# Down projection of a two-block network: a third of its depth as seven half-width block products

### Which function is being tuned?

```python
def _conv_glu_mlp(x, w_up, conv_w, w_down):
    hdn = jnp.einsum('bsd,df->bsf', x, w_up)
    hdn = _causal_dwconv(hdn, conv_w)
    g, u = jnp.split(hdn, 2, axis=-1)
    return jnp.einsum('bsf,fd->bsd', jax.nn.silu(g) * u, w_down)   # (512 x 2816) @ (2816 x 1024)

def first_block(x, ...):
    ...
    n2 = _rms_norm(h, mlp_norm_w[l])
    h = h + _conv_glu_mlp(n2, w_up[l], mlp_conv_w[l], w_down[l])
    return _rms_norm(h, final_norm_w)

# second_block (pre-norm, attention and pooling, convolution mixer) follows on its result
```

### What does the change do?

The first 8 of the 22 depth tiles are taken out of the ordinary order and computed last for each pair of output tiles, by Strassen's scheme in Winograd's form: weights of 1024 x 256 are cut into 2 x 2 blocks of 512 x 128, the operand of 1024 x 512 into 2 x 2 blocks of 512 x 256, and seven products of 512 x 128 by 512 x 256 replace eight. Each product is one half of the rings (four weight blocks, 12 matmuls), with 256 tokens where an ordinary matmul has 512. A pair of output tiles thus has 15 halves where it had 12, and 84 matmuls of 256 tokens where it had 48 of 512. VectorE makes four sums of the operand's blocks once (their hi part on ScalarE, the lo part on VectorE) and four sums of the weight blocks for each pair; four products go to PSUM banks of their own, from which VectorE adds combinations into `res`; three accumulate onto the ordinary part. The loads of the raw slots follow the new order of groups. Everything behind the down projection is renumbered (not shown).

```diff
-U1, U2, U3, U4, U5, U6, U7, U8 = 0, 32, 40, 84, 108, 126, 134, 158
+U1, U2, U3, U4, U5, U6, U7, U8 = 0, 32, 40, 84, 114, 132, 140, 164
+DOWN_HALVES = 15
+DOWN_GROUPS = 12
...
 def split_when_free(p):
+    if p == U5 // 2:
+        return 2 * U5 - 7
...
+        XS2 = at("x_sums2", [P, 4, 2, 256], F32R, 32768 + 24576)
+        XS3 = at("x_sums3", [P, 4, 2, 256], F32R, AR + 28672)
+        XS4 = at("x_sums4", [P, 4, 2, 256], F32R, AR + 36864)
+        XSUM = (ACTS[:, 0:4, :, 256:512], XS2[:, :, :, :], XS3[:, :, :, :], XS4[:, :, :, :])
+        WSUM = at("w_sums", [P, 2, 4, P], F32, AR + 45056)
+        XF = at("x_sums_f", [P, 5, 4, 256], F32, 32768)
+        YSUM = at("y_sums", [P, 2, 256], F32, AR + 26624)
...  SyncE
-            with sp.Fori(0, 2) as i:
-                for j in range(6):
-                    sp.wait_ge(w_lo, i * 24 + 4 * (U4 // 2 + j - 1))
-                    g = j % 3
-                    pair(0, j % 2, w_down, i * 512 + 256 * (j // 3), r0=g * D, n=8 if g < 2 else 6)
+            for q in range(DOWN_GROUPS):
+                j, g = q // 3, (1, 2, 0)[q % 3]
+                if q < 2:
+                    sp.wait_ge(w_lo, 2 * U4 - 4 + 4 * q)
+                else:
+                    sp.wait_ge(w_lo, 2 * U4 + DOWN_HALVES * ((q - 2) // 3) + (4, 8, 15)[(q - 2) % 3])
+                pair(0, q % 2, w_down, j * 256, r0=g * D, n=8 if g < 2 else 6)
...  weights of a half
+                if g < 2:
+                    return r[:, kn * (i % 2):kn * (i % 2) + kn, (i // 2) * P:(i // 2) * P + P]
+                return (r[:, 0:4, 0:P], WSUM[:, 1, :, :], WSUM[:, 0, :, :], r[:, 0:4, P:2 * P],
+                        r[:, 4:8, 0:P], WSUM[:, 0, :, :], r[:, 4:8, P:2 * P])[i]
...  ScalarE
+                    j, g, q = d
+                    if g == 2 and q in (1, 2, 3, 5):
+                        act.wait_ge(wsum_ready, 4 * j + (0, 2, 2, 3, 0, 4)[q])
+                    r = U4 // 2 + 3 * j + g
+                    act.wait_ge(raw_in[r % 2], 16 * loads_of_group(r))
+                    act.wait_ge(half_done, n - 3)
+                    nc.scalar.activation(ring_half(WH, n), raw_half(n), ACT.Copy).then_inc(w_hi, 1)
+                    return
...
+            def x_sum_hi(i):
+
+                act.wait_ge(xsum_f, (1, 2, 2, 3)[i])
+                nc.scalar.activation(XSUM[i][:, :, 0, :], XF[:, (1, 4, 2, 0)[i], :, :], ACT.Copy) \
+                    .then_inc(xsum_hi, 1)
+
+            x_sums_at = {8: (0, 1), 10: (2,), 12: (3,)}
+            for n in range(2 * U4 + 3, 2 * U5 + 1):
+                r = n - 2 * U4
+                if r >= DOWN_HALVES and r % DOWN_HALVES == 3:
+                    k = 2 * (r // DOWN_HALVES) - 2
                     from_down(k)
                     from_down(k + 1)
+                for i in x_sums_at.get(r, ()):
+                    x_sum_hi(i)
+                split_hi(n)
...  VectorE
+            def x_quarter(out, k0, t0):
+
+                hi, lo = (f32(ACTS[:, k0:k0 + 4, q, t0:t0 + 256]) for q in range(2))
+                step(v.tensor_tensor(out, hi, lo, ADD))
+
+            def x_sum_lo(i):
+
+                dve.wait_ge(xsum_hi, i + 1)
+                v.tensor_tensor(XSUM[i][:, :, 1, :], XF[:, (1, 4, 2, 0)[i], :, :], f32(XSUM[i][:, :, 0, :]), SUB) \
+                    .then_inc(xsum_lo, 1)
+
+            def w_sums(j):
+
+                g = 3 * j + 2
+                dve.wait_ge(raw_in[g % 2], 16 * loads_of_group(U4 // 2 + g))
+                if j > 0:
+                    dve.wait_ge(w_lo, 2 * U4 + DOWN_HALVES * j)
+                w11, w12, w21, w22 = (RAW[:, g % 2, k0:k0 + 4, c0:c0 + P] for c0 in (0, P) for k0 in (0, 4))
+                v.tensor_tensor(WSUM[:, 0, :, :], w21, w22, ADD).then_inc(wsum_ready, 1)
+                dve.wait_ge(wsum_ready, 4 * j + 1)
+                v.tensor_tensor(WSUM[:, 1, :, :], WSUM[:, 0, :, :], w11, SUB).then_inc(wsum_ready, 1)
+                v.tensor_tensor(w21, w11, w21, SUB).then_inc(wsum_ready, 1)
+
+            def last_w_sum(j):
+
+                g = 3 * j + 2
+                dve.wait_ge(w_lo, 2 * U4 + DOWN_HALVES * j + 11)
+                dve.wait_ge(wsum_ready, 4 * j + 3)
+                v.tensor_tensor(WSUM[:, 0, :, :], RAW[:, g % 2, 4:8, 0:P], WSUM[:, 1, :, :], SUB) \
+                    .then_inc(wsum_ready, 1)
+
+            def part_sums(j):
+
+                p1, p6, p5, p7 = (PS[:, b, 0:256] for b in (4, 5, 6, 7))
+                u, z = YSUM[:, 0, :], YSUM[:, 1, :]
+                r0, r1 = RES[:, 2 * j, :], RES[:, 2 * j + 1, :]
+                dve.wait_ge(half_done, 2 * U4 + DOWN_HALVES * j + 9)
+                step(v.tensor_copy(u, p1))
+                v.tensor_tensor(r0[:, 0:256], p1, r0[:, 0:256], ADD)
+                last_w_sum(j)
...
+            x_quarter(XF[:, 0, :, :], 0, 0)
...
+            x_sum_lo(0)
+            x_sum_lo(1)
+            w_sums(0)
+            x_quarter(XF[:, 0, :, :], 4, 0)
+            v.tensor_tensor(XF[:, 0, :, :], XF[:, 0, :, :], XF[:, 4, :, :], SUB).then_inc(xsum_f, 1)
+            x_sum_lo(2)
+            x_sum_lo(3)
+            part_sums(0)
             for k in range(KT):
-                tile_done(U4 + 6 * (k // 2) + 4 + k % 2)
+                dve.wait_ge(half_done, 2 * U4 + DOWN_HALVES * (k // 2) + 14 + k % 2)
...
+                if k % 2 == 1 and k < KT - 1:
+                    w_sums((k + 1) // 2)
+                    part_sums((k + 1) // 2)
...  TensorE
+            def part_product(n, out, x, first, last=True):
+
+                for s_ in (w_hi, w_lo):
+                    pe.wait_ge(s_, n + 1)
+                for k in range(4):
+                    ins = three(out, WH[:, n % 4, k, :], WL[:, n % 4, k, :], x[:, k, 0, :], x[:, k, 1, :],
+                                first and k == 0, last and k == 3)
+                return ins
+
+            def seven_products(j):
+
+                n = 2 * U4 + DOWN_HALVES * j + 8
+                x11, x21, x22 = (ACTS[:, k0:k0 + 4, :, t0:t0 + 256] for k0, t0 in ((0, 0), (4, 0), (4, 256)))
+                c1, c2 = (PS[:, (M4 + 2 * j + t) % 4, :] for t in range(2))
+                pe.wait_ge(xsum_lo, 1)
...
+                for i, (b, x) in enumerate(((4, x11), (5, XSUM[1]), (6, XSUM[0]), (7, XSUM[2]))):
+                    if j == 0:
+                        pe.wait_ge(xsum_lo, (1, 2, 2, 3)[i])
+                    ins = part_product(n + i, PS[:, b, 0:256], x, True)
+                    ins.then_inc(half_done, 1)
+                part_product(n + 4, c1[:, 0:256], x21, False, False).then_inc(half_done, 1)
+                part_product(n + 5, c1[:, 256:512], x22, False).then_inc(half_done, 1)
+                pe.wait_ge(xsum_lo, 4)
+                part_product(n + 6, c2[:, 0:256], XSUM[3], False).then_inc(half_done, 1)
+
+            for j in range(4):
+                for t in range(2):
+                    m = M4 + 2 * j + t
+                    pe.wait_ge(bank_free, m - 3)
                     for hf in range(2):
+                        half_unit(2 * U4 + DOWN_HALVES * j + 2 * t + hf, PS[:, m % 4, :], ACTS, 8 + 4 * hf, 4,
+                                  hf == 0, False)
+                pe.wait_ge(ff_hi, FT)
+                pe.wait_ge(ff_lo, FT)
+                for t in range(2):
+                    m = M4 + 2 * j + t
+                    for hf in range(2):
+                        half_unit(2 * U4 + DOWN_HALVES * j + 4 + 2 * t + hf, PS[:, m % 4, :], ACTS, 16 + 3 * hf, 3,
+                                  False, False)
+                seven_products(j)
```

More of the change, by code:

```diff
@@ L48 @@
 NPAR = 520
-U1, U2, U3, U4, U5, U6, U7, U8 = 0, 32, 40, 84, 108, 126, 134, 158
-UNITS = 166
+U1, U2, U3, U4, U5, U6, U7, U8 = 0, 32, 40, 84, 114, 132, 140, 164
+UNITS = 172
 M1, M2, M3, M4, M5, M6, M7, M8 = 0, 32, 40, 84, 92, 110, 118, 143
 PAIRS = UNITS // 2
+DOWN_HALVES = 15
+DOWN_GROUPS = 12
 FILL = {1: 0, 2: 1, 3: 2, 5: 3, 6: 4, 7: 5, 8: 6}
@@ L118, in squares_before, with group, slot, loads_of_group @@
     return 8 * (st if st < 3 else st - 1)
-def loads_before(p):
[L123 to L126, removed]
+def group(p):
+    return p if 2 * p < U5 else p - U5 // 2 + U4 // 2 + DOWN_GROUPS
+def slot(p):
+    return group(p) % 2
+def loads_of_group(r):
+    n = 0
+    for q in range(r % 2, r + 1, 2):
+        n += 1 if q < 2 else 3 if group(U6 // 2) <= q < group(U7 // 2) else 2
+    return n
+def loads_before(p):
+    return loads_of_group(group(p))
+def down_half(n):
+    if not 2 * U4 <= n < 2 * U5:
+        return None
+    j, r = divmod(n - 2 * U4, DOWN_HALVES)
+    return j, min(r // 4, 2), r % 4 if r < 8 else r - 8
 def build(nc, a, const, out):
@@ L336, in build @@
         ff_prod, ff_hi, ff_lo = sem("ff_product"), sem("ff_hi"), sem("ff_lo")
+        xsum_f, xsum_hi, xsum_lo = sem("x_sums_made"), sem("x_sums_hi"), sem("x_sums_lo")
+        wsum_ready = sem("w_sums_ready")
         sig_done = sem("sigmoid_done")
@@ L376, in wide_pair @@
                 for k in (0, 2):
```

(91 more changed lines are left out.)

### What did one profiled run look like?

The page is one execution under the profiler, slowest core; times in us unless marked ns, Lnnn a source line. Parts: engine busy times, 40 slices in busy tenths (PEclk is TensorE's granted clock), DMA queues, the critical chain, the costliest instruction groups (busy, mean ns, idle before and its releaser), DMA issues.

```text
span 1084.9 us, 16129 instructions
## 1 busy us (share of the span) xinstructions
PE 1076.5 (99%) x5872; PEld 873.5 (81%) x5872; DVE 665.1 (61%) x967; ACT 460.3 (42%) x808; POOL 495.3 (46%) x373
## 2 busy tenths in 40 slices
PE   9999999999999999999999999999999999999997
PEld 7788877788888888888888888877778878888886
DVE  6877966337856666666641222548854768986863
ACT  6335421445653333333323334345554644243663
POOL 5445431132645444444454445433347567532451
PEclk9999999999999999999999999999999999999999
DMA  9953621331323223322322325421215122212222
GB/s 245 140 90 61 95 51 29 112 84 40 98 97 103 91 92 101 98 95 88 106 86 89 107 78 150 123 78 57 61 44 150 58 79 79 79 40 79 77 79 78
DMA packets 101721, 97.27 MB, mean 90 GB/s; under 512 B 4896, under 2 KB 95776, under 8 KB 101280
## 3 DMA queue, kind: packets, MB, share of 16 engines
q1 hardware_dynamic: 101232, 95.71, 32.4%
q10 hardware_dynamic: 432, 0.79, 0.2%
HBM read 94.38 MB, written 2.10 MB: 89 GB/s over the span
## 4 chain that ended last, share of the span: by engine, by line
PE 97%; DVE 1%; DMA 1%; POOL 0%; SPq 0%; issue 0%; ACT 0%; DVEq 0%
PE ps L1989 27%; PE ps L1991 27%; PE ps L1990 27%; PE ps L2563 4%; PE ps L2227 1%; DMA raw<-in_w_in 1%; PE ps L2497 1%; PE ps L2508 1%; DVE tt L1398 1%; PE ps L2485 1%; PE ps L2277 1%; PE ps L2262 0%; PE ps L2545 0%; PE ps L2320 0%; PE ps L2332 0%; PE ps L2220 0%
## 5 line engine op out<-in xcount | busy, mean ns | idle before, releaser
L544 POOL TENSOR_TENSOR w_lo<-raw,w_hi 128x512 fp32r<-128x512 f32 (+1 forms) x330 | 445.6, 1361 | 560.9 <-ACT w_hi L665 553.6
L665 ACT ACTIVATE w_hi<-raw 128x512 fp32r<-128x512 f32 (+1 forms) x330 | 201.3, 621 | 253.2 <-PE ps L1991 234.0
L1989 PE MATMUL ps<-x_a,w_hi 128*128 128x512 f32 x616 | 247.9, 402 | 1.2 <-POOL w_lo L544 0.8
L1991 PE MATMUL ps<-x_a,w_lo 128*128 128x512 f32 x616 | 240.2, 390 | 0.0
L1990 PE MATMUL ps<-x_a,w_hi 128*128 128x512 f32 x616 | 240.1, 390 | 0.0
L1989 PE MATMUL ps<-x_b,w_hi 128*128 128x512 f32 x416 | 162.2, 390 | 0.0
L1991 PE MATMUL ps<-x_b,w_lo 128*128 128x512 f32 x416 | 161.8, 389 | 0.0
L1990 PE MATMUL ps<-x_b,w_hi 128*128 128x512 f32 x416 | 161.8, 389 | 0.0
L1989 PEld LDWEIGHTS ps<-x_a,w_hi 128*128 128x128 f32 x616 | 115.7, 188 | 33.2 <-issue 7.2
L1990 PEld LDWEIGHTS ps<-x_a,w_hi 128*128 128x128 f32 x616 | 115.8, 188 | 24.6 <-issue 2.2
L1991 PEld LDWEIGHTS ps<-x_a,w_lo 128*128 128x128 f32 x616 | 115.6, 188 | 24.7
(11 more groups left out here) (361 smaller groups left out, 1508.4 us busy)
## 6 DMA issues: line engine op xcount, KB each, us to landing
raw<-in_w_up SPq DMA_DIRECT2D x44, 512.0 KB, 4.4
raw<-in_w_in SPq DMA_DIRECT2D x31, 512.0 KB, 8.1
raw<-in_c_w_in SPq DMA_DIRECT2D x24, 512.0 KB, 4.6
raw<-in_a_w_in SPq DMA_DIRECT2D x18, 512.0 KB, 4.4
raw<-in_w_down SPq DMA_DIRECT2D x16, 512.0 KB, 4.4
raw<-in_w_out SPq DMA_DIRECT2D x8, 512.0 KB, 4.5
raw<-in_c_w_out SPq DMA_DIRECT2D x8, 512.0 KB, 4.4
raw<-in_w_down SPq DMA_DIRECT2D x8, 384.0 KB, 3.4
```

Of the source, the lines that this page charges most:

```text
L544: nc.gpsimd.tensor_tensor(ring_half(WL, n), raw_half(n), f32(ring_half(WH, n)), SUB) \
L665: nc.scalar.activation(ring_half(WH, n), raw_half(n), ACT.Copy).then_inc(w_hi, 1)
L1989: mm(out, w_hi_, x_hi_, start=first, stop=False)
L1991: return mm(out, w_lo_, x_hi_, start=False, stop=last)
```

### What were the times without the change?

| | |
|---|---|
| median of 3 runs | 1086.67 us |
| the profiled execution, its span | 1086.96 us, 1084.9 us |
| TensorE matmul / weight load busy | 99% / 81% |
| VectorE, ScalarE, GpSimd busy | 61%, 42%, 46% |
| chain that ended last, TensorE's share | 97% |
| granted TensorE clock | 0.998 of full speed |
| down projection on TensorE | 553.5 to 673.2 us, 528 matmuls |

### What was expected?

TensorE was taken to bound the kernel: 1.2 us less per pair, 4.6 us for four pairs, minus stalls of 0.5 us in the first pair and perhaps 0.5 at the end, net about 3.6 us: 1083.0 us, range 1080.8 to 1086.6.

### Faster or slower?

About level: a run takes 0.46% more time than it did.

The changed kernel took 1091.55 us (median of 5 runs, 1091.41 to 1091.9) beside 1086.58 us for the kernel before in the same session: 5.0 us slower, ratio 1.0046 with a 95% interval of 1.0031 to 1.0061. The forecast was 1083.0 us with a range of 1080.8 to 1086.6.

What follows compares the result with a forecast made beforehand.

Steps and rivals of the forecast that it cites:

- TensorE bounds the stage: Down projection: the chain of waits is 97% TensorE, so only what TensorE issues there and its new waits count.
- A short matmul at 0.116 us, 1.2 us saved per pair: Per pair of output tiles, 84 matmuls of 256 tokens take 9.7 us where 48 of 512 took 10.9 us.
- A stall of 0.5 us in the first pair: First pair: VectorE's first combination comes near 576 us, the fourth weight sum behind it; TensorE stalls an estimated 0.5 us.
- Half a microsecond lost at the start of the next stage: After the down projection: last two output tiles finish 1.4 us apart, not 4.1, delaying the next operand perhaps 0.5 us.
- The strongest rival: Short matmuls pay part of the weight load: 0.147 us each, 1.4 us more per pair; slower by over 0.2% given 0.17.

### Why was the prediction wrong?

The main cause of the 5.0 us: in the first pair of output tiles VectorE's sums (both inputs in SBUF) and GpSimd's subtractions for the low weights ran one after the other instead of side by side, and TensorE waited for weights. The last weight sum of that pair began at 583.9 us where it began at 577.4 in a run whose sums (nearly all of them) read one input from PSUM, and the first pair took 36.3 us where it took 29.7 there. That run, with the same number and size of operations and the same waits but other values in the sums, took 1084.87 us against 1091.55.

1. **TensorE bounds the stage, so only what it issues and what it waits for counts: right.** 84 matmuls of 256 tokens replaced 48 of 512 per pair of output tiles, and new waits in the first pair cost more than that won.

2. **A short matmul at 0.116 us, 1.2 us saved per pair: right in kind, too large.** They followed each other every 0.120 us: 84 x 0.120 = 10.1 us against 48 x 0.227 = 10.9, 0.8 saved; a whole pair went from 29.9 us to 29.3 in the changed kernel and 29.2 in the run with an ordinary first pair. The forecast had taken the pace from bursts of 32 and 34 weight loads, but the matmuls in these bursts have 128 tokens (kernel before, groups by form; busy us, mean ns), so they could not show what 256 tokens cost:

```profile
L2409 PE MATMUL ps<-kq 128*128 128x128 f32 x32 | 3.7, 275 | 0.0
```

   And half the tokens take a little more than half of a 512-token matmul's 0.227 us.

3. **A stall of 0.5 us in the first pair: this step failed.** It added up VectorE's operations at 1.2 us and GpSimd's halves at 1.38 us as if each engine ran undisturbed. The first pair lost 7.2 us against the 29.1 us that it took with nearly all of GpSimd's subtractions for that pair left out. The sums were stretched: three of 128 x 1024 took 5.96 us where they take 3.75, the first weight sum 1.76 us where it takes 0.69. GpSimd's halves were handed over every 2.2 us where one alone takes 1.3. The Trainium skill (SBUF — State Buffer, section Who interferes with whom) has a rule for this: a VectorE instruction with two SBUF inputs contends with a GpSimd instruction that reads SBUF, and the one that issues first has the shared ports for its whole length; one with at most one SBUF input does not, outside the two-port modes. The runs agree with that rule: with the second input in PSUM the sums took 1.22 us and GpSimd's half 1.30.

   The hint was in the trace of before. There, too, an operation of VectorE with SBUF inputs alone met GpSimd near the end of the down projection (timeline of the kernel before):

```profile
670.07 1.30 POOL L544 TENSOR_TENSOR w_lo<-raw,w_hi 128x512 fp32r<-128x512 f32 x1 [0.75 <-ACT w_hi L665]
...
670.79 1.13 DVE L1286 SCALAR_TENSOR_TENSOR x_a<-res,params,x_a 128x512 fp32r<-128x512 f32 x1 [0.79 <-ACT x_a L682]
...
674.87 0.76 DVE L1286 SCALAR_TENSOR_TENSOR x_a<-res,params,x_a 128x512 fp32r<-128x512 f32 x1 [0.79 <-ACT x_a L682]
```

   The same operation takes 0.76 us alone and 1.13 us when GpSimd is at work as it starts; it ends 0.55 us after GpSimd does. A group's mean hides this; two lengths of one form in a timeline show it.

4. **Half a microsecond lost at the start of the next stage: about right.** Its operand came late in the changed kernel, and TensorE waited for VectorE's `x_a` until 682.95 us; that stage took 5.89 us up to its sums of squares where it took 5.45 before. The span grew by 5.1 us, of which the down projection has about 4.5. The forecast gave as the reason that the last two output tiles finish closer together; VectorE's additions into `res` shortly before were stretched as well (1.50 us at 672.82 where the same size takes 0.42), and how much each has of the 0.4 us was not measured.

5. **The strongest rival, that a short matmul pays for its weight load (0.147 us, 1092.5 us in all): near the measured time by luck, not by its cause.** The pace of 0.120 us was kept wherever the weights were there.

6. **The clock was not the cause.** After a wait of TensorE of 2.48 us the matmuls of the first pair stood 0.21 us apart for a while, the lower of the clock's two levels (1.2 for 2.4 GHz; granted 0.90 over the stretch). With ten matmuls put into the wait the granted clock stayed at 1.00 and the kernel still took 1091.73 us, because TensorE was waiting for weights anyway.

With the first pair's conflict taken away the parts do add up: 4 x 0.7 us less, some 0.4 us lost at the next stage's start, 1084.2 us; the run without GpSimd's low parts in the first pair measured 1084.01. With the first pair computed in the ordinary way and the other three by seven products, nothing left out, the kernel took 1084.67 us, 0.18% below the kernel before (0.08 to 0.27%).

### What carries over to other kernels?

A chain on VectorE beside a busy GpSimd is not costed by adding clean durations: for operations whose inputs both lie in SBUF, add the GpSimd work that falls into the same stretch, as if the two were one engine. That is an upper bound: here the chain from the first operand sum to the last weight sum took 25.4 us where it takes 18.0 without GpSimd's subtractions, 7.4 more, and those subtractions take about 10.8 us when little holds them up. One-time preparations (here the operand sums) belong into a stretch that has slack, not into the first of several equal rounds; the other three rounds here won 0.6 us each, and the first lost 6.4. With the sums made during an ordinary first round they were stretched as much, but TensorE did not wait for them. When a change adds work to an engine that is "only 61% busy", look at the stretch itself: over the first pair VectorE was busy 34.9 of 36.4 us, its waits for GpSimd counted in, and even without the conflict 26.6 of 29.1.

### What did the runs show of the hardware that was not expected?

Operations of VectorE with both inputs in SBUF and subtractions of GpSimd ran one after the other, as the end times show: 572.39, 573.51 and 574.06 us for three whose records begin at 571.17, 571.68 and 572.30. The wait does not show as idle time but as a longer record. One of VectorE's inputs in PSUM was enough to avoid it (1.22 us for a sum and 1.30 for a half, side by side). And a fall of the granted clock can cost nothing where TensorE waits anyway: with it and without it the first pair's second half took 17.3 us.
